# Moving the weighing of two units' probabilities from the end of an even unit to the middle of the odd unit behind it

### What is the reference?

```python
proj = x @ w_in[l]                      # (1024, 1024) @ (1024, all branches)
...
def _forgetting_attention(q, k, v, logf):
    cum = jnp.cumsum(logf, axis=1).transpose(0, 2, 1)
    for i in range(seq // Q_BLOCK):
        q0, end = i * Q_BLOCK, (i + 1) * Q_BLOCK
        s = jnp.einsum('bqhd,bkhd->bhqk', q[:, q0:end], k[:, :end]) * scale
        decay = cum[:, :, q0:end, None] - cum[:, :, None, :end]
        s = jnp.where(causal, s + decay, -jnp.inf)
        p = jax.nn.softmax(s, axis=-1)
        outs.append(jnp.einsum('bhqk,bkhd->bqhd', p, v[:, :end]))
...
merged = gates[0] * y_a + gates[1] * y_b + gates[2] * y_c + gates[3] * y_m
x = layer_norm(ALPHA * x + merged @ w_out[l])
```

### Which lines change?

In an odd unit from the third on, `weigh` of the two units before it now stands between the first streamed steps and the unit's transposes. It stood at the end of the even unit, just ahead of those streamed steps. ScalarE's and VectorE's halves of taking its result out of `po` (`out_shift`, `out_add`) move one unit later in their lists. The number of operations of every kind stays the same.

```diff
                     stream_part(s + S_C, S_C, 4 * u, cut)
                     if u == 0 and c:
                         weigh(c - 1, UNITS // 2 - 1)
+                    if u % 2 and u > 1:
+                        weigh(c, u // 2 - 1)
                     turn(c, u)
                     if u + 2 < UNITS or not last:
                         scores(c, u + 2)
                     stream_part(s + S_C, S_C, cut, 4 * u + 4)
-                    if u % 2 == 0 and u:
-                        weigh(c, u // 2 - 1)
...
-                    if k % 2 and k > 1:
-                        n = k // 2 - 1
+                    if k % 2 == 0 and k > 2:
+                        n = k // 2 - 2
                         out_shift(n // (NT // 2), n, PV_PAIR * c + n, first=c + n == 0)
...
                 turned_hi(c, UNITS - 1)
                 if not last:
                     exp(c, UNITS + 1)
+                out_shift(1, UNITS // 2 - 2, PV_PAIR * c + UNITS // 2 - 2)
...
-                    if k % 2 and k > 1:
-                        n = k // 2 - 1
+                    if k % 2 == 0 and k > 2:
+                        n = k // 2 - 2
                         out_add(n // (NT // 2), n, zc(n), PV_PAIR * c + n)
                 turned_lo(c, UNITS - 1)
                 if not last:
                     biased(c, UNITS + 1)
+                out_add(1, UNITS // 2 - 2, zc(UNITS // 2 - 2), PV_PAIR * c + UNITS // 2 - 2)
```

### Where does the old version spend its time?

The page is one execution under the profiler, slowest core; times in us unless marked ns, Lnnn a source line. Parts: engine busy times, 40 slices in busy tenths (PEclk is TensorE's granted clock), DMA queues, the critical chain, the costliest instruction groups (busy, mean ns, idle before and its releaser), DMA issues.

```text
span 1222.1 us, 15758 instructions
## 1 busy us (share of the span) xinstructions
PE 1203.0 (98%) x5704; PEld 999.2 (82%) x5704; DVE 781.5 (64%) x1285; ACT 539.5 (44%) x992; POOL 693.5 (57%) x550
## 2 busy tenths in 40 slices
PE   7999999999999999999999999999999999999997
PEld 6888888888888888888888888888888888878886
DVE  4723765677566674438587665666666786876755
ACT  5433434344443443557354565656556444315000
POOL 5677887887777777777226444455533225547000
PEclk9999999999999999999999999999999999999999
DMA  8022131232323423234412111111002533376131
GB/s 278 1 69 69 35 104 35 69 138 101 106 105 103 138 104 104 104 105 148 162 53 56 32 53 52 35 53 46 24 18 92 191 111 116 105 260 241 66 130 69
DMA packets 91277, 118.61 MB, mean 97 GB/s; under 512 B 6072, under 2 KB 72632, under 8 KB 91200
## 3 DMA queue, kind: packets, MB, share of 16 engines
q1 hardware_dynamic: 91200, 117.60, 29.2%
HBM read 92.39 MB, written 25.20 MB: 96 GB/s over the span
## 4 chain that ended last, share of the span: by engine, by line
PE 86%; DVE 7%; ACT 3%; issue 2%; DMA 1%; POOL 1%; DVEq 0%; SPq 0%; ACTq 0%
PE pj L745 11%; PE pj L746 11%; PE pj L747 11%; PE pj L816 5%; PE pj L817 5%; PE pj L818 5%; PE pj L1074 4%; PE pt L746 3%; PE pt L747 3%; PE pt L745 3%; PE po L930 3%; PE pt L917 2%; PE po L1074 2%; PE pt L1074 2%; PE pj L833 2%
## 5 line engine op out<-in xcount | busy, mean ns | idle before, releaser
L1571 POOL TENSOR_TENSOR ring_lo<-w_pair,ring_hi 128x512 fp32r<-128x512 f32 x168 | 232.3, 1385 | 111.3 <-ACT ring_hi L1130 111.1
L1624 POOL TENSOR_TENSOR w_lo<-w_raw,w_hi 128x128 fp32r<-128x128 f32 (+1 forms) x104 | 111.2, 1088 | 161.6 <-ACT w_hi L1220 159.5
L1130 ACT ACTIVATE ring_hi<-w_pair 128x512 fp32r<-128x512 f32 x168 | 105.1, 628 | 160.6 <-PE pj L747 108.6
L1785 DVE SCALAR_TENSOR_TENSOR po<-glu,cwa,po 128x512 f32<-128x512 f32 x232 | 159.4, 747 | 20.6 <-ACT po L1181 20.6
L745 PE MATMUL pj<-t_hi,ring_hi 128*128 128x512 f32 x392 | 152.8, 390 | 0.3 <-DVE slot L1749 0.3
L746 PE MATMUL pj<-t_lo,ring_hi 128*128 128x512 f32 x392 | 152.5, 389 | 0.0
L747 PE MATMUL pj<-t_hi,ring_lo 128*128 128x512 f32 x392 | 152.5, 389 | 0.0
L816 PE MATMUL pj<-xT_hi,w_hi 128*128 128x512 f32 x320 | 126.5, 395 | 0.0
L817 PE MATMUL pj<-xT_lo,w_hi 128*128 128x512 f32 x320 | 125.4, 392 | 0.0
L818 PE MATMUL pj<-xT_hi,w_lo 128*128 128x512 f32 x320 | 125.0, 391 | 0.0
L1664 POOL TENSOR_SCALAR probs<-probs,rinv 128x128 f32<-128x128 f32 (+3 forms) x32 | 57.9, 1810 | 110.8 <-DVE rinv L2103 110.8
(11 more groups left out here) (344 smaller groups left out, 2952.1 us busy)
## 6 DMA issues: line engine op xcount, KB each, us to landing
w_pair<-in_w_in SPq DMA_DIRECT2D x28, 1024.0 KB, 5.2
gate_scratch<-slot SPq DMA_DIRECT2D x16, 1024.0 KB, 4.0
gate<-gate_scratch SPq DMA_DIRECT2D x32, 512.0 KB, 3.8
w_raw<-in_w_in SPq DMA_DIRECT2D x20, 512.0 KB, 3.9
z_scratch<-slot SPq DMA_DIRECT2D x8, 512.0 KB, 2.6
bias<-cum_scratch SPq DMA_DIRECT2D x8, 512.0 KB, 3.8
wout_raw<-in_w_out SPq DMA_DIRECT2D x8, 512.0 KB, 5.5
x_tok<-in_x SPq DMA_DIRECT2D x8, 512.0 KB, 4.3
```

The lines of the kernel that those rows point to most:

```text
L1130: nc.scalar.activation(ring_hi[:, j % RING, :, :], w_src(u, p), ACT.Copy).then_inc(s_rhi, 1)
L1571: nc.gpsimd.tensor_tensor(ring_lo[:, j % RING, :, :], w_src(u, p), ring_hi[:, j % RING, :, :], ALU.subtract).then_inc(s_rlo, 1)
L1624: nc.gpsimd.tensor_tensor(w_lo[:, j % 2, k, :], w_raw[:, j % 2, k, :], w_hi[:, j % 2, k, :], ALU.subtract).then_inc(s_wlo, 1)
L1785: nc.vector.scalar_tensor_tensor(out=acc if n < PAD_A else src, in0=src, scalar=cwa[:, ct, n:n + 1], in1=acc, op0=ALU.mult, op1=ALU.add).t ...
```

### How long did it take before?

| What | Value |
|---|---|
| median of 3 runs | 1223.47 us |
| profiled execution | 1223.87 us, span 1222.1 us |
| TensorE matmul (PE) busy | 1203.0 us, 98% |
| TensorE weight load (PEld) busy | 999.2 us, 82% |
| VectorE (DVE) busy | 781.5 us, 64% |
| GpSimd (POOL) busy | 693.5 us, 57% |
| ScalarE (ACT) busy | 539.5 us, 44% |
| granted TensorE clock | 0.999 of full speed |

### What happened to the run time?

New time over old: 1.0229, so slower.

The changed kernel takes 1251.8 us (median of 5 runs, 1250.87 to 1251.95) against 1223.71 us before in the same comparison: ratio 1.0229, 95% interval 1.0216 to 1.0242. It is 28.1 us slower; the forecast was 1250.5 us, 27 us slower.

The account below looks back on a forecast made before the run. The prediction took TensorE, in its fixed order, to set the attention stage's time. No work removed; 22.3 us of idle time at 16 places plus 5 us at units 4 and 12 gave 1250.5 us, 80% range 1243 to 1258.

Parts of the forecast that it names:

- first term: Odd units' transposes after two-batch even units: six streamed matmuls, 1.39 us, return as idle TensorE time at 16 places: 22.3 us.
- second term: Units 4 and 12 of a pair: later exponentials delay GpSimd's scaling, up to 0.98 us at 8 places; estimated 5 us total.
- counter-case: Odd units' transposes find their bank free by another route; swap only reorders full TensorE: 1223 us; within 0.2% chance 0.04.

### Why was the prediction right?

**The main cause.** The loss is TensorE standing idle ahead of an odd unit's transposes at 16 places. (A unit is one block of 128 queries of one head; the weighing is the product of two units' probabilities with the values.) The weighing must end before ScalarE may copy the even unit's transposed probabilities over those that the weighing reads; VectorE then takes the remainder; and only then is the bank free into which the odd unit is to be transposed. Before, TensorE ran six streamed matmuls, of the projection of other columns, while this chain ran; now they stand ahead of the weighing, and it has nothing to do meanwhile. These 16 waits grew from 2.9 us to 25.0 us in all, 22.1 us of the 28.1 us measured. With the weighing moved at just the units where this chain exists (5, 7, 13 and 15 of each pair of heads) the kernel took 1246.12 us, 22.4 us over the kernel before.

**The wait is the buffer's.** With a second pair of buffers for four units of the first pair of heads, so that there the copy need not wait for the weighing in front of the odd unit's transposes, the four waits of that pair vanished, the other twelve stayed at about 1.56 us each, and the kernel took 1243.88 us, 7.9 us less than with the full change. So it is neither the bare order of TensorE's list nor the load of the other engines.

**The size of the first term.** The forecast took six streamed matmuls at 0.232 us, 1.39 us at 16 places, 22.3 us. It could take the whole of them because the transposes already waited 0.18 us at each place before: the end of the chain, not the end of the streamed steps, set their start, so no slack had to be used up first. The wait went from 0.18 to 1.56 us, 1.38 us each.

**The second term.** The forecast put 5 us on GpSimd's scaling of the probabilities of units 4 and 12, which starts later because the exponential ahead of it follows a held copy on ScalarE: at most 0.98 us at each of eight places, of which it took few to be without slack. The mechanism was right, but "few" was not. The run that moves the weighing only at units 3, 9 and 11 holds this term nearly alone and took 1230.48 us, 6.8 us over the kernel before (4.9 to 8.6 by its interval). In the trace of the changed kernel, seven of the eight places pay: the transposes start 0.78 to 0.93 us later behind the last streamed matmul than before, 5.9 us in all, so the term was about 1 us low. Unit 12 of the first pair, the last streamed matmul and the transposes, before and then after:

```profile
697.48 0.39 PE L818 MATMUL pj<-xT_hi,w_lo 128*128 128x512 f32 x1
697.71 0.71 PE L917 MATMUL pt<-ident,probs 128*128 128x128 f32 x5
...
700.31 0.39 PE L818 MATMUL pj<-xT_hi,w_lo 128*128 128x512 f32 x1
701.33 0.77 PE L917 MATMUL pt<-ident,probs 128*128 128x128 f32 x5 [0.63 <-POOL probs L1665]
```

The distance was 0.23 us, with no wait, and is 1.02 us. Only at unit 12 of the last pair is nothing lost: there the scaling takes 1.89 us instead of 2.77 or 2.91, and the weight load waits 0.16 us without holding up the transposes' matmuls.

**What costs nothing.** The evacuations of the weighing's result also moved, one unit later on ScalarE and VectorE. With them moved alone the kernel took 1223.96 us, ratio 1.0003 (0.9993 to 1.0013).

**The way that did not happen.** The forecast named as its counter-case that the odd unit finds its bank free by another route and the swap merely reorders a full TensorE, 1223 us. That holds at the units 3, 9 and 11, whose even neighbours have one batch, so that their own transposes go to the other bank: none of their transposes waits for VectorE. It fails at the units with two-batch neighbours.

The Trainium skill, page "TensorE: Matmul & The Clock Gate", section "Step-by-step: what each phase is for", says that matmuls stay in program order and that only weight loads are pulled ahead. The trace agrees: in the 1.56 us of idle time none of the scores and streamed matmuls that stand behind the transposes moved forward to fill it.

The Trainium skill, page "Perfetto Trace Analysis", section "Optimization Strategy", reads a gap that repeats on the engine that should be full as a possible sign of too few buffers. The trace agrees: 16 gaps of 1.56 to 1.57 us, and the second pair of buffers took away all four that it reached. But it was the order that opened them: with the same buffers they were 0.18 us each before the change.

### What carries over to other kernels?

When a step is moved, look at whom its end releases and not only at what it waits for: a step with equal work on either side of it can still be the start of a chain through other engines that comes back to its own engine. Independent work belongs between the step that releases a buffer and the step that needs the result of the refill; if the needing step already waits a little there, what is taken from between comes back whole as idle time, here 1.38 us of the 1.39 us at each place. Where the order can't be kept, a second buffer cuts the chain.

### What was not expected of the hardware?

GpSimd's scaling of 128x640 took 2.91 us, longer than the same operation on 128x896, 2.53 us. The timeline after: the latter at unit 6 of the second pair, then VectorE and GpSimd at unit 12 of the third pair and of the last pair:

```profile
749.97 2.53 POOL L1665 TENSOR_SCALAR probs<-probs,rinv 128x896 f32<-128x896 f32 x1 [3.17 <-DVE rinv L2104]
...
859.52 1.20 DVE L2074 TENSOR_TENSOR k_stack_lo<-k_raw,k_stack_hi 64x1024 fp32r<-64x1024 f32 x1
859.71 2.77 POOL L1665 TENSOR_SCALAR probs<-probs,rinv 128x640 f32<-128x640 f32 x1 [6.00 <-DVE rinv L2104]
...
940.19 0.29 DVE L2090 CUSTOM_DVE_ANT_0 probs<-pj,bdiag 128x128 f32<-128x128 f32 x1
940.30 1.89 POOL L1665 TENSOR_SCALAR probs<-probs,rinv 128x640 f32<-128x640 f32 x1 [5.99 <-DVE rinv L2104]
```

The last pair has no next keys to prepare, so VectorE's `k_stack_lo` is missing there, and the scaling takes 1.89 us. With `k_stack_lo` it takes 2.77 us, of which the first 1.01 us (859.71 to 859.52 + 1.20) lie beside it; the 1.76 us left are about the undisturbed time. So the scaling seems to stand still while VectorE finishes that operation, and without this unit 4 (2.91 us) and unit 12 would have had an estimated 0.9 to 1.0 us more slack for a later exponential (2.77 and 2.91 less 1.89). No run changed it, so this rests on the rows alone.

Which of the two starts first seems to matter. Unit 2 of the first pair and then of the second, with VectorE's `q_stack`:

```profile
649.87 1.22 DVE L2068 TENSOR_TENSOR q_stack<-q_raw,q_stack 64x1024 fp32r<-64x1024 f32 x1
649.94 2.27 POOL L1665 TENSOR_SCALAR probs<-probs,rinv 128x384 f32<-128x384 f32 x1 [0.98 <-DVE rinv L2104]
...
730.28 1.25 POOL L1665 TENSOR_SCALAR probs<-probs,rinv 128x384 f32<-128x384 f32 x1 [0.95 <-DVE rinv L2104]
730.67 1.27 DVE L2068 TENSOR_TENSOR q_stack<-q_raw,q_stack 64x1024 fp32r<-64x1024 f32 x1
```

With VectorE 0.07 us ahead the scaling of 128x384 takes 2.27 us, 1.02 us more than the 1.25 us that it takes elsewhere. With the scaling 0.39 us ahead the two run beside each other for 0.86 us, and neither takes more than 0.05 us longer.

The Trainium skill, page "SBUF — State Buffer", section "SBUF: two separate sides", says that VectorE and GpSimd share a port pair that one of them holds for a whole instruction, an operation of VectorE with two inputs in SBUF among those that take it, while the other fully blocks. The rows in which VectorE starts first agree with it: `k_stack_lo` has two such inputs, and 2.77 - 1.89 = 0.88 us is near the 1.01 us of overlap. The rows in which the scaling starts first do not: `q_stack`, with two such inputs as well, took 1.27 us beside it, against 1.22 us.
